# Root table load, root inputs and the order of the pair product in the norm tail of a hybrid decoder step

## The edit

It does three things. A root of a constant, whose result nobody reads, is taken by ScalarE ahead of the first squares and again behind the expert loop. The final roots read the square sums directly, with scale 1/1024 and a column that holds epsilon as bias, in place of two steps on VectorE and ScalarE. The pair product for tile 2 is issued between the second and the third part of the last combine, not behind the third.

```diff
+        idle, eps = small[:, 152:153], small[:, 153:154]
...
             act.dma_start(C[:, :], consts[:, 0:C_N]).then_inc(consts_in, 16)
 
+            act.wait_ge(consts_in, 16)
+            act.activation(idle, ones[:, 0:1], ACT.Sqrt)
             for i in range(NT):
                 if i == 0:
                     act.wait_ge(x_in, 32)
                 if i == 2:
-                    act.wait_ge(S["pads"], 1)
+                    act.wait_ge(S["pads"], 2)
                 act.activation(XTf[:, 0:1024], X[:, i, :], ACT.Square, accum_out=ssq[:, i:i + 1]).then_inc(S["ssq_ok"], 1)
...
+            act.activation(idle, ones[:, 0:1], ACT.Sqrt)
             act.wait_ge(acc_done, 1)
             act.activation(junk[:, 2, 0:512], PS[:, LATE, :], ACT.Square, accum_out=ssq[:, 2:3]).then_inc(fssq, 1)
+            act.wait_ge(pair_done, 1)
+            act.activation(std[:, 2:3], PS[:, GATE, 0:1], ACT.Sqrt, scale=1.0 / D, bias=eps).then_inc(fstd, 1)
             for i in range(2):
                 act.wait_ge(acc_done, i + 2)
                 act.activation(junk[:, i, :].rearrange("p (h n) -> p h n", h=2), PS[:, OB[i][0]:OB[i][0] + 2, :], ACT.Square,
                                accum_out=ssq[:, i:i + 1]).then_inc(fssq, 1)
-                act.wait_ge(fvar, i + 1)
-                t = (2, 0)[i]
-                act.activation(std[:, t:t + 1], var[:, t:t + 1], ACT.Sqrt).then_inc(fstd, 1)
-            act.wait_ge(fvar, NT)
-            act.activation(std[:, 1:2], var[:, 1:2], ACT.Sqrt).then_inc(fstd, 1)
+                act.wait_ge(fssq, i + 2)
+                act.activation(std[:, i:i + 1], ssq[:, i:i + 1], ACT.Sqrt, scale=1.0 / D, bias=eps).then_inc(fstd, 1)
...
+            pe.wait_ge(tail_in, 16 * 4)
             for i in (2, 0, 1):
                 combine([i]).then_inc(acc_done, 1)
-            pe.wait_ge(tail_in, 16 * 4)
-            pe.wait_ge(fssq, 1)
-            mm(PS[:, GATE, 0:1], pair, ssq[:, 2:3], start=True, stop=True).then_inc(pair_done, 1)
+                if i == 0:
+                    pe.wait_ge(fssq, 1)
+                    mm(PS[:, GATE, 0:1], pair, ssq[:, 2:3], start=True, stop=True).then_inc(pair_done, 1)
...
             v.memset(X[64:128, 2, :], 0.0).then_inc(S["pads"], 1)
+            v.memset(eps, EPS).then_inc(S["pads"], 1)
...
-            dve.wait_ge(pair_done, 1)
-            v.tensor_scalar(var[:, 2:3], PS[:, GATE, 0:1], 1.0 / D, EPS, ALU.mult, ALU.add).then_inc(fvar, 1)
-            dve.wait_ge(fssq, 2)
-            v.tensor_scalar(var[:, 0:1], ssq[:, 0:1], 1.0 / D, EPS, ALU.mult, ALU.add).then_inc(fvar, 1)
             dve.wait_ge(fstd, 1)
             own(v.reciprocal(rstd[:, 2:3], std[:, 2:3]))
             v.scalar_tensor_tensor(fin[:, 2, 0:512], PS[:, LATE, :], rstd[:, 2:3], gfin2, ALU.mult, ALU.mult).then_inc(y_ok, 1)
-            dve.wait_ge(fssq, 3)
-            v.tensor_scalar(var[:, 1:2], ssq[:, 1:2], 1.0 / D, EPS, ALU.mult, ALU.add).then_inc(fvar, 1)
             for i in range(2):
                 dve.wait_ge(fstd, i + 2)
```

More of the change, by code:

```diff
@@ L285, in hybrid_step @@
         turned, acc_done, pair_done = sem("turned"), sem("acc_done"), sem("pair_done")
-        fssq, fvar, fstd, y_ok = sem("fssq"), sem("fvar"), sem("fstd"), sem("y_ok")
+        fssq, fstd, y_ok = sem("fssq"), sem("fstd"), sem("y_ok")
         w1_v = w1.rearrange("l e (c p k) n -> p (l e) c (k n)", p=P, k=2)
```

## The program it belongs to

```python
def rms_norm(x, g):
    xf = x.astype(jnp.float32)
    y = xf * lax.rsqrt(jnp.mean(xf * xf, axis=-1, keepdims=True) + RMS_EPS)
    return (y * g.astype(jnp.float32)).astype(x.dtype)

# start of the layer
split_in(rms_norm(xp, attn_norm_g[l]) @ w_in[l])       # 256 x 1024
split_in(rms_norm(xs, attn_norm_g[l]) @ w_in[l])       # 64 x 1024
...
# end of the kernel
xp = xp + mo[:Bp * Sp].reshape(Bp, Sp, D_MODEL)
xs = xs + mo[Bp * Sp:].reshape(Bs, Ss, D_MODEL)
y_prompt = rms_norm(xp, final_norm_g)
y_sample = rms_norm(xs, final_norm_g)
```

## Baseline

| what | value |
| --- | --- |
| median of three runs | 1202.6 us |
| the profiled execution's own time | 1201.81 us |
| its span in the trace | 1200.0 us |
| mean granted TensorE clock | 0.958 of full |
| TensorE matmul busy | 1084.8 us, 90% |
| VectorE busy | 281.6 us, 23% |
| ScalarE busy | 184.7 us, 15% |
| ScalarE table loads in the expert loop (L591) | 33, mean 1283 ns |
| HBM over the span | 362 GB/s |

### One profiled run, no edit

The page is one execution under the profiler, slowest core; times in us unless marked ns, Lnnn a source line. Parts: engine busy times, 40 slices in busy tenths (PEclk is TensorE's granted clock), DMA queues, the critical chain, the costliest instruction groups (busy, mean ns, idle before and its releaser), DMA issues.

```text
span 1200.0 us, 13476 instructions
## 1 busy us (share of the span) xinstructions
PE 1084.8 (90%) x4855; PEld 430.7 (36%) x4856; DVE 281.6 (23%) x648; ACT 184.7 (15%) x373; POOL 92.8 (8%) x133
## 2 busy tenths in 40 slices
PE   5982898899999999999999999999999998999996
PEld 4751445333333333333333333333333333333332
DVE  1997713411112111111111111111111111111112
ACT  3550602011111111111111111111111111111112
POOL 0590000000000000000000000000000000000000
PEclk9995888799999999999999999999999999999998
DMA  9800835299999996999999999999999999999981
GB/s 313 312 23 0 291 151 231 75 372 425 425 425 425 425 425 250 425 427 425 424 426 426 423 425 426 425 424 425 426 425 425 425 427 426 424 426 424 423 362 44
DMA packets 52171, 429.84 MB, mean 358 GB/s; under 512 B 6191, under 2 KB 13767, under 8 KB 19364
## 3 DMA queue, kind: packets, MB, share of 16 engines
q1 hardware_dynamic: 48684, 421.10, 85.0%
q0 software_dynamic: 3328, 8.17, 1.8%
q10 hardware_dynamic: 144, 0.38, 0.1%
HBM read 430.29 MB, written 4.62 MB: 362 GB/s over the span
## 4 chain that ended last, share of the span: by engine, by line
PE 49%; DMA 41%; DVE 8%; ACT 1%; issue 1%; SPq 0%; DVEq 0%; ACTq 0%
DMA W<-in_w_dram 40%; PE PS L926 16%; PE PS L947 15%; DVE WA L1017 3%; DVE WA L1014 3%; PE PS L811 3%; PE PS L649 2%; PE PS L918 2%; PE PS L682 1%; PE PS L645 1%; PE PS L638 1%; DMA WA<-in_state_conv_dram 1%; PE PS L620 1%; PE PS L632 1%; PE PS L867 1%
## 5 line engine op out<-in xcount | busy, mean ns | idle before, releaser
L947 PE MATMUL PS<-W,XT 128*64 128x512 f32 x1056 | 254.1, 625 | 51.0 <-DMA W<-in_w_dram 47.2
L926 PE MATMUL PS<-WB,X 128*64 128x512 f32 x1088 | 236.4, 592 | 0.0
L926 PE MATMUL PS<-WA,X 128*64 128x512 f32 x1024 | 222.4, 592 | 0.0
L1213 DVE TENSOR_SCALAR X<-PS 128x512 f32<-128x512 f32 x33 | 22.8, 692 | 606.4 <-PE PS L926 606.4
L947 PEld LDWEIGHTS PS<-W,XT 128*64 128x64 f32 x1056 | 75.8, 142 | 181.7 <-issue 125.6
L926 PEld LDWEIGHTS PS<-WB,X 128*64 128x64 f32 x1088 | 78.2, 137 | 155.3 <-issue 155.3
L926 PEld LDWEIGHTS PS<-WA,X 128*64 128x64 f32 x1024 | 73.5, 137 | 146.8 <-issue 146.8
L591 ACT ACTIVATE X<-X 128x512 f32<-128x512 f32 x33 | 20.8, 629 | 482.0 <-DVE X L1213 482.0
L1329 POOL COPY gcol<-stab 128x1 uint32 x33 | 6.1, 184 | 884.2 <-PE PS L638 884.2
L1200 DVE TENSOR_TENSOR X<-PS,par 128x512 f32<-128x512 f32 x34 | 23.5, 692 | 203.4 <-PE PS L638 203.4
L598 ACT COPY XT<-PS 128x512 f32<-128x512 f32 x33 | 19.4, 586 | 314.0 <-PE PS L947 314.0
(11 more groups left out here) (242 smaller groups left out, 660.1 us busy)
## 6 DMA issues: line engine op xcount, KB each, us to landing
WA<-in_w_dram SPq DMA_DIRECT2D x64, 2048.0 KB, 26.0
WB<-in_w_dram SPq DMA_DIRECT2D x64, 2048.0 KB, 25.5
W<-in_w_dram SPq DMA_DIRECT2D x64, 2048.0 KB, 24.8
WB<-in_w_in_dram SPq DMA_DIRECT2D x5, 1024.0 KB, 12.0
WB<-in_w_in_dram SPq DMA_DIRECT2D x1, 2048.0 KB, 14.5
W<-in_w_out_dram SPq DMA_DIRECT2D x1, 2048.0 KB, 18.4
W<-in_w_out_dram SPq DMA_DIRECT2D x2, 1024.0 KB, 9.7
h_rows<-M POOLq DMA_DIRECT2D x3, 512.0 KB, 7.4
```

The source lines that it names most:

```text
L926: last = mm(PS[64 * n:64 * n + 64, s, :], xTe[:, o:o + SLOTS], w1buf[u][:, c, q:q + 512], start=False, stop=(c == 3 and k == 1))
L947: last = mm(PS[64 * n:64 * n + 64, MIX, :], hT[:, s, h, :], w2buf[:, 4 * h + s, 512 * n:512 * n + 512], start=(s == 0 and h == 0), stop=(s ...
```

## A guess before measuring

The prediction took the expert-weight stream and TensorE to bound the kernel up to its last microseconds; front 0, tail 1.6 us off: 1202.6 - 1.6 = 1201.0 us, range 1200.3 to 1202.0, within 0.2% at 0.87.

## On the chip

Run time stayed within half a per cent, down by 0.2%.

| kernel | median | lowest to highest | runs |
| --- | --- | --- | --- |
| before | 1201.8 us | 1199.89 to 1203.73 | 11 |
| after | 1199.41 us | 1197.59 to 1201.08 | 11 |

The ratio is 0.998, with a 95% interval of 0.9972 to 0.9988: the change takes 1.4 to 3.4 us off. The eleven runs of before include the three shown ahead of the prediction; their median is 0.8 us lower than that of those three, 1202.6 us.

What follows compares the result with a forecast made beforehand.

Steps and rivals of the forecast that it cites:

- The root's table load moves into idle time: Tail, ScalarE: the 1.28 us load begins about 1187.97, where idle time begins, and ends at 1189.25; first square about 1189.47.
- ahead of the combine's third part: Tail, TensorE: the pair product runs at about 1190.28 for 0.38 us instead of at 1190.98.
- The two scale-and-epsilon steps on VectorE as part of the gain: Tail, VectorE: these two instructions are counted within the 1.6 us taken off the end, without a size of their own.
- The sum for the tail, 1.6 us: Tail end: VectorE's last multiply starts near 1194.0 where it stood at 1195.59, 1.6 us off the end.
- the forecast's 0.2: Tail, ScalarE: each final root of tile 0 or 1 was counted as 0.2 us.
- The earlier root table at the front gives nothing: First 16 us: the 1.28 us load lies off the path, as TensorE reached the token transposes in order only at 16.68.
- The way to a slower end: Front: constants landing only at about 14.0 put token transposes 2.2 us later, time 1203.2 us; slower by over 0.2%: 0.03.
- The starting point: Whole kernel: the time before the change was taken as 1202.6 us, from which 1.6 us was subtracted.
- a gain of over 0.2%: Whole kernel: a time below 1200.2 us would need a gain at the front too; chance 0.10.
- both long squares' first part: Tail before the change: ScalarE ran this from 1189.17, ahead of the table load at 1191.38.

## Looking back

### Why the prediction had the mechanism right and its range still missed

The main cause of the measured 2.4 us is the tail, and the trace shows 1.83 us of it: from the start of ScalarE's last copy in the expert loop to the end of VectorE's last multiply (the stretch) the kernel took 9.50 us before and 7.67 after, and again 7.67 when the root at the front was left out. The table load in ScalarE's idle time and the early pair product make it up, together with roots that read the square sums directly. The interval of the measured gain, 1.4 to 3.4 us, holds 1.83. The forecast was 1201.0 us and the result 1199.41, 1.59 us less: 0.8 of that is the starting time, 0.24 the size of the tail's gain, and 0.55 stays open.

- **The root's table load moves into idle time, right.** Before, ScalarE was idle for 1.22 us ahead of its first square behind the loop. The load fills that, and the first square starts 2.01 us after the last copy's start, where 2.10 was forecast and 1.80 stood before. The root behind the loop alone shortened the stretch by 1.08 us, and left out of the whole change it cost 0.63 us. The Trainium skill ("ScalarE: Activation LUTs", section "What ACT_TABLE_LOAD costs") puts a switch at about 1283 ns for the load and 1380 ns for a drain. The trace agrees on the load, 1.28 us, and not on the drain: before, ScalarE's previous instruction ended at 1191.35, the load began at 1191.38 and the root followed at 1192.67, 1.29 us after the load's start; the measurement decides.
- **The pair product (which adds the two halves of a sample token's square sum) ahead of the combine's third part, right, and it needs the other parts.** The forecast had it 2.91 us behind the last copy's start; it came at 2.76. With it put back behind the third part the stretch was 8.53 us, 0.86 longer; as the only edit it gave nothing, 9.50 us. Moving one wait early pays only where its reader can be early too.
- **The two scale-and-epsilon steps on VectorE as part of the gain: not shown by themselves.** The roots that read the square sums directly were never the only edit. With the root behind the loop and a late pair product, the stretch was 8.53 us with them and 8.42 without, so there they gave nothing; what they give beside the early pair product was not measured.
- **The sum for the tail, 1.6 us, mis-sized.** It measured 1.83. The forecast laid ScalarE's squares, sum reads and roots end to end, and they overlap: in the trace of the changed kernel the square of tile 0 begins at 1189.99, 0.10 us before the root of tile 2 ends at 1190.09, and that of tile 1 at 1191.33, 0.09 us before the next root ends. The last multiply began 6.39 us behind the last copy's start, where 6.63 was forecast. Against that, the root of tile 0 or 1 with epsilon from a column takes 0.29 us, where it took 0.20 with nothing to add, so the forecast's 0.2 was short. Both sizes agree with the Trainium skill ("ScalarE: Activation LUTs", section "What ACT_TABLE_LOAD costs"), which gives about 93 ns for a pointer operand and as much for the overlap of neighbours.
- **The earlier root table at the front gives nothing, right as far as the runs can tell.** The scaled tokens were ready at 15.01 and not at 16.05, and TensorE came to them at 16.88, later than the 16.68 of before, in its order behind the parameter rows. With the root at the front as the only edit the kernel took 1202.29 us against 1201.62, ratio 0.9994 to 1.0012, so a gain of over 0.7 us is ruled out and a smaller one is not. With everything but the root behind the loop the stretch was 1.20 us shorter and the time at most 1.3 us shorter (ratio 0.9989 to 1.0009), which leaves at most about 0.1 us for the front. And ScalarE's last copy began on average at 1187.67 us in the four traces with the root at the front and at 1187.68 in the four without.
- **The way to a slower end, that the constants hold up the first square of the kernel, did not come.** They had landed by 5.19 and the tokens at 8.67.
- **The starting point, and the width of the range: the step that failed, beside the size of the tail.** The forecast of 1201.0 us took 1.6 off 1202.6, the median of three runs that lay 0.4 us apart. Eleven runs of the same kernel have a median of 1201.8 and spread over 3.8 us. From there, 1201.8 less the measured 1.83 is 1200.0, already below the range of 1200.3 to 1202.0. The range reached 0.7 us below the forecast, less than the start alone was off by. The forecast also tied a gain of over 0.2% (below 1200.2 us) to a gain at the front; the measured gain is 0.2% without one that any run shows.
- **What stays open is 0.6 us**, between the 1.83 of the tail and the 2.4 of the medians. The two traces differ ahead of the tail by 0.72 us, from TensorE instructions of other lengths and, the other way, from a longer weight transfer. Such a lead comes without the front's root too: with the front of before the 24 token transposes took from 3.83 to 4.94 us in four traces, with the root at the front from 3.53 to 4.32, and the last copy began anywhere from 1186.48 to 1189.95 us without that root and from 1186.65 to 1189.00 with it. That makes run-to-run spread the likelier reading; it is not proved for the medians.
- **A slip without effect on the sum.** The forecast says that before the change "both long squares' first part" ran ahead of the load. The trace shows one square of 512 columns (1189.17) and one of 1024 (1190.24) ahead of it, and the second long square behind it.

### What to carry to other kernels

A table load, a late operand and an extra step in one chain do not add up: alone they gave 1.08 us (load), 0 (pair product), and together, with roots that read the square sums directly, 1.83 us. Follow who reads the early result before counting it. And before a change of 0.1% is put against a time, ask how far single runs of the old kernel lie apart: three that agree within 0.4 us came from a spread of 3.8, and the length of the changed stretch in the trace, the same to 0.01 us in two traces with the same code there, said more than the medians.

### What the runs showed of the hardware

A transpose of 128x128 fp32 values on TensorE mostly took 421 or 272 ns, at one and the same recorded clock. In the busy time by stretch of time, for the instructions that write or read PSUM (length, then busy time with number of instructions for PE, PEld, DVE and ACT, then granted clock, DMA share, GB/s) this is before:

```profile
18.50:19.00 0.50, 0.50 (x4) 0.50 (x3) 0.16 (x1) 0.34 (x1) 1.00 1.10 346
```

and this after:

```profile
18.50:19.00 0.50, 0.50 (x7) 0.50 (x6) 0.20 (x1) 0.50 (x2) 1.00 1.10 348
```

Four and seven transposes fall in the same half microsecond, both with a granted clock of 1.00, the 2.4 GHz level, behind a TensorE that had been idle until about 14.2 us. So the record of the clock shows no step here; the lengths of equal instructions do, and what makes them change is not shown. Between two kernels whose code to there differs by one memset of 0.06 us, TensorE's next stage began at 21.04 and 22.47 us: 1.11 us of that is the transposes (3.83 and 4.94 us) and 0.32 the later landing of the parameter rows (13.97 and 14.29). The Trainium skill ("TensorE: Matmul & The Clock Gate", section "What you observe") also has the place of the change of pace vary from run to run.
